# A depthwise convolution of 31 taps: two of its eight tiles moved from the matrix engine to the vector engine

## The diff under test

Tiles 0 and 1 are no longer convolved on PE. DVE computes them as 31 taps each, in place in `CV` (`cv_tap`): a multiply by the first tap with the bias added, then 30 multiply-adds. The 62 steps are a background generator, the two tiles by turns, started after round 0's unit a; the units of the conformer take four steps a tile, and seven are written behind each remaining convolution on PE. Tiles 0 and 1 need no spread and no `WD`; their taps are laid out plainly by the host. `U` has six rows (tiles 6 and 7 take rows 2 and 3), so the waits on earlier spreads shrink, and `AB` becomes an alias of `SGM`. The sum over tiles starts with tiles 2 and 3 and takes tiles 0 and 1 after tile 5. `pace` is set to 0 behind the conformer's norm and to 1.45 behind its last whole convolution.

```diff
-    m.U, m.UX, m.CV, m.AB, m.SGM, m.taps = phase(
-        ("U", [P, 4, 576], F32), ("UX", [P, 2, 4, 2, 576], F32),
-        ("CV", [P, KT, 512], F32), ("AB", [P, 2, 512], F32), ("SGM", [P, 2, 512], F32),
+    m.U, m.UX, m.CV, m.SGM, m.taps = phase(
+        ("U", [P, 6, 576], F32), ("UX", [P, 2, 4, 2, 576], F32),
+        ("CV", [P, KT, 512], F32), ("SGM", [P, 2, 512], F32),
         ("taps", [P, KT, 4, 8], F32))
+    m.AB = m.SGM
...
     s = p.norm(512, ("gs", layer, 0), (layer, 0))
     x = ("xn", s, 0, 512)
+    p.pace = 0.0
...
     def convolve(k):
         p.do("cv_conv", k, *p.bank())
-        p.do("cv_total", k)
+        if k > 2:
+            p.do("cv_total", k, k - 1)
+
+    def two_on_vector():
+        for j in range(31):
+            for k in range(2):
+                p.do("cv_tap", k, j)
+                yield True
...
-            elif t == 1:
+            elif t == 1 and c:
                 p.do("cv_spread", c)
-            if t == 1:
+            if t == 1 and c:
                 p.do("cv_taps", 2 * c)
                 if c < 3:
                     p.do("cv_taps", 2 * c + 1)
 
-        p.linear("cv_w1_2", 0, 0, KT, 1024 + c * 256, 256, x, evac_g, outer=c == 0,
+        p.linear("cv_w1_2", 0, 0, KT, 1024 + c * 256, 256, x, evac_g, adv=4, outer=c == 0,
                  streams=None if c else (0, 1))
-        p.linear("cv_w1_2", 0, 0, KT, c * 256, 256, x, evac_a)
+        p.linear("cv_w1_2", 0, 0, KT, c * 256, 256, x, evac_a, adv=4)
+        if c == 0:
+            p.background.append(two_on_vector())
         for k in (2 * c - 2, 2 * c - 1):
-            if k >= 0:
+            if k >= 2:
                 if k == KT - 4:
                     p.do("tables", LNEXP)
                 convolve(k)
+                p.advance(7)
                 if k == KT - 3:
                     p.do("cv_taps", KT - 1)
+    p.drain()
+    p.pace = 1.45
+    p.do("cv_total", 0, KT - 3)
+    p.do("cv_total", 1, 0)
     p.flush()
...
+def rows_of(k):
+
+    return k if k < 6 else k - 4
...
     def cv_a(k, t, b, u):
-        w.wait_ge(("acc", b, u), ("cv_s", k), "cv_pads", ("ux", k // 2 - 2) if k >= 4 else None)
+        w.wait_ge(("acc", b, u), ("cv_s", k), "cv_pads", ("ux", 1) if k >= 6 else None)
...
     def cv_taps(k):
-        w.wait_ge("taps", "consts", ("conv", k - 2) if k >= 2 else None)
+        w.wait_ge("taps", "consts", ("conv", k - 2) if k >= 4 else None)
...
+    def cv_tap(k, j):
+        out = m.CV[:, k, :].rearrange("p (s t) -> p s t", s=2)
+        rows = m.U[:, k, :].rearrange("p (s t) -> p s t", s=2)[:, :, j:j + S]
+        taps = m.taps[:, k, :, :].rearrange("p g j -> p (g j)")
+        if j == 0:
+            w.wait_ge("taps", "params", "cv_pads", ("cv_u", k))
+            e.tensor_scalar(out, rows, taps[:, 0:1], param(m, "cv_dwb_2", k), ALU.mult, ALU.add).then_inc(
+                *dve.says(("cv_tap", k, j)))
+            return
+        w.wait_ge(("cv_tap", k, j - 1))
+        e.scalar_tensor_tensor(out=out, in0=rows, scalar=taps[:, j:j + 1], in1=out, op0=ALU.mult, op1=ALU.add).then_inc(
+            *dve.says(("cv_tap", k, j), ("cv_sum", k) if j == 30 else None))
+
+    def cv_total(k, other):
+        w.wait_ge(("cv_sum", k), ("cv_sum", 2) if k == 3 else ("cv_add", other))
+        e.tensor_tensor(m.SA[:, :], m.CV[:, 2, :] if k == 3 else m.SA[:, :], m.CV[:, k, :], ALU.add).then_inc(
+            *dve.says(("cv_add", k)))
...
     def cv_spread(c):
 
-        w.wait_ge(("cv_u", 2 * c + 1), ("conv", 2 * c - 3) if c >= 2 else None)
+        w.wait_ge(("cv_u", 2 * c + 1))
...
+    arrays["taps"][:, 0:2] = taps[:, 0:256].reshape(32, 2, P).transpose(2, 1, 0).reshape(P, 2, 4, 8)
```

More of the change, by code:

```diff
@@ L1325, in spread_one @@
         e.dma_start(m.UX[32 * i:32 * i + 32, k // 2 % 2, g, k % 2, 0:572],
-                    m.U[32 * g:32 * g + 32, k % 4, i:i + 572]).then_inc(*signal.says((name, k)))
+                    m.U[32 * g:32 * g + 32, rows_of(k), i:i + 572]).then_inc(*signal.says((name, k)))
 def sync(e, w, m, p, T, sig):
@@ L2318, in cv_a @@
     def cv_a(k, t, b, u):
-        w.wait_ge(("acc", b, u), ("cv_s", k), "cv_pads", ("ux", k // 2 - 2) if k >= 4 else None)
+        w.wait_ge(("acc", b, u), ("cv_s", k), "cv_pads", ("ux", 1) if k >= 6 else None)
         e.scalar_tensor_tensor(
-            out=m.U[:, k % 4, :].rearrange("p (s t) -> p s t", s=2)[:, :, 15:271],
+            out=m.U[:, rows_of(k), :].rearrange("p (s t) -> p s t", s=2)[:, :, 15:271],
             in0=m.ps[b].rearrange("p (s t) -> p s t", s=2), scalar=param(m, "cv_b1_2", k),
@@ L2331, in cv_taps @@
             *dve.says(("wd", k)))
[L2333 to L2337, removed]
+    def cv_tap(k, j):
[14 more added lines that the diff above has]
+            *dve.says(("cv_add", k)))
     def cv_add_part(i):
         at = slice(i * S, (i + 1) * S)
-        w.wait_ge(("cv_sum", KT - 2, i), ("cv_add", KT - 3))
+        w.wait_ge(("cv_sum", KT - 2, i), ("cv_add", 1))
         e.tensor_tensor(m.SA[:, at], m.SA[:, at], m.CV[:, KT - 2, at], ALU.add).then_inc(
@@ L2417, in vector @@
         "na_scores": na_scores, "na_softmax": na_softmax, "na_ctx_scores": na_ctx_scores, "na_turn": na_turn,
-        "na_mix": na_mix, "cv_a": cv_a, "cv_taps": cv_taps, "cv_total": cv_total, "cv_add_part": cv_add_part, "cv_center_part": cv_center_part,
+        "na_mix": na_mix, "cv_a": cv_a, "cv_taps": cv_taps, "cv_tap": cv_tap, "cv_total": cv_total, "cv_add_part": cv_add_part, "cv_center_part": cv_center_part,
         "cv_norm_part": cv_norm_part, "cv_silu_part": cv_silu_part, "sc_v": sc_v, "sc_conv": sc_conv, "sc_b": sc_b, "sc_halves": sc_halves, "mlp_up": mlp_up,
@@ L2487, in cv_spread @@
                 e.dma_start(m.UX[32 * i:32 * i + 32, c % 2, g, :, 0:572],
-                            m.U[32 * g:32 * g + 32, 2 * (c % 2):2 * (c % 2) + 2, i:i + 572]).then_inc(
+                            m.U[32 * g:32 * g + 32, 2 * c:2 * c + 2, i:i + 572]).then_inc(
                     *sig[f"ux{c % 2}"].says(("ux", c)))
```

## The computation

```python
mod_l = (silu_c @ mod_w[i] + mod_b[i]).reshape(b, N_MOD, 1, D_MODEL)
...
m_l = modulate(rmsnorm(x, norm2_g[i]), mod_l[:, 3], mod_l[:, 4])
x = x + mod_l[:, 5] * sq_relu_mlp(m_l, mlp_w1[i], mlp_w2[i])
```

```python
u = h @ w1 + b1
a, g = jnp.split(u, 2, axis=-1)
u = a * jax.nn.sigmoid(g)
u = dwconv(u, dw) + dwb            # 31 taps for each channel
u = jax.nn.silu(layernorm(u, ln_g, ln_b))
return u @ w2 + b2
```

## Baseline

| | |
|---|---|
| runs, median (lowest to highest) | 2990.13 us (2978.36 to 2990.96), 3 runs |
| profiled execution, its own time | 2982.12 us |
| span of the profiled execution | 2980.3 us |
| mean granted clock of PE | 0.99 of full speed |
| busy share PE, DVE, ACT, POOL | 97%, 67%, 40%, 12% |

### Its profile

The page is one execution under the profiler, slowest core; times in us unless marked ns, Lnnn a source line. Parts: engine busy times, 40 slices in busy tenths (PEclk is TensorE's granted clock), DMA queues, the critical chain, the costliest instruction groups (busy, mean ns, idle before and its releaser), DMA issues.

```text
span 2980.3 us, 43521 instructions
## 1 busy us (share of the span) xinstructions
PE 2892.8 (97%) x18080; PEld 2527.0 (85%) x18080; DVE 2006.0 (67%) x3284; ACT 1201.3 (40%) x1993; POOL 352.5 (12%) x542
## 2 busy tenths in 40 slices
PE   8999999889999999999999999999999999998998
PEld 7999999889997778888866888888888888876898
DVE  7776877668655567777744677777777777544665
ACT  5444444554544444222414532223243222433543
POOL 0000000000023210000231100010010000243000
PEclk9999999999999999999999999999999999999999
DMA  7444675347555425555473355454545555555453
GB/s 246 164 163 149 219 240 185 123 157 250 188 121 90 73 50 156 164 168 164 133 195 90 98 161 168 160 166 132 161 128 163 162 163 169 117 93 81 142 184 128
DMA packets 362277, 451.85 MB, mean 152 GB/s; under 512 B 12656, under 2 KB 332432, under 8 KB 362080
## 3 DMA queue, kind: packets, MB, share of 16 engines
q1 hardware_dynamic: 326976, 329.83, 34.5%
q0 software_dynamic: 34944, 118.65, 16.9%
q10 hardware_dynamic: 160, 0.59, 0.1%
HBM read 438.60 MB, written 1.05 MB: 148 GB/s over the span
## 4 chain that ended last, share of the span: by engine, by line
PE 84%; DVE 9%; ACT 5%; issue 1%; DMA 1%; POOL 0%; DVEq 0%; SPq 0%; ACTq 0%
PE ps L1391 23%; PE ps L1392 23%; PE ps L1406 23%; DVE lo L1996 3%; PE ps L1430 2%; PE ps L1439 1%; PE ps L1431 1%; PE ps L1594 1%; DVE NB L2027 1%; PE ps L1581 1%; PE ps L1403 1%; ACT hi L1666 1%; PE ps L1387 1%; PE ps L1569 1%; PE ps L1388 1%
## 5 line engine op out<-in xcount | busy, mean ns | idle before, releaser
L1996 DVE TENSOR_TENSOR lo<-raw,hi 128x1024 fp32r<-128x1024 f32 (+1 forms) x626 | 741.4, 1225 | 247.8 <-ACT hi L1666 246.7
L1391 PE MATMUL ps<-XN,hi 128*128 128x256 f32 (+1 forms) x2784 | 862.9, 331 | 5.8 <-DVE SO L2260 3.8
L1392 PE MATMUL ps<-XN,hi 128*128 128x256 f32 (+1 forms) x2784 | 854.6, 328 | 0.0
L1666 ACT ACTIVATE hi<-raw 128x1024 fp32r<-128x1024 f32 (+1 forms) x626 | 620.7, 1040 | 437.6 <-PE ps L1406 417.1
L1391 PEld LDWEIGHTS ps<-XN,hi 128*128 128x128 f32 x2784 | 530.7, 191 | 70.4 <-issue 13.0
L1392 PEld LDWEIGHTS ps<-XN,hi 128*128 128x128 f32 x2784 | 530.9, 191 | 44.6
L2072 DVE CUSTOM_DVE_ANT_0 MX<-MW,C 128x1024 bf16<-128x1024 f32 x384 | 477.2, 1243 | 133.5 <-DMA MW<-in_mod_w 126.8
L1406 PE MATMUL ps<-XN,lo 128*128 128x256 f32 (+1 forms) x2752 | 511.6, 328 | 0.0
L1406 PEld LDWEIGHTS ps<-XN,lo 128*128 128x128 f32 x2752 | 424.4, 191 | 45.6
L1391 PE MATMUL ps<-H,hi 128*128 128x512 f32 (+1 forms) x1072 | 367.1, 355 | 0.0
L1392 PE MATMUL ps<-H,hi 128*128 128x512 f32 (+1 forms) x1072 | 366.5, 354 | 0.0
(11 more groups left out here) (265 smaller groups left out, 3539.2 us busy)
## 6 DMA issues: line engine op xcount, KB each, us to landing
raw<-in_mlp_w SPq DMA_DIRECT2D x128, 1024.0 KB, 5.3
MW<-in_mod_w POOLq DMA_DIRECT2D x192, 512.0 KB, 3.8
raw<-in_ffn_w_in SPq DMA_DIRECT2D x44, 1024.0 KB, 5.3
raw<-in_attn_w_in SPq DMA_DIRECT2D x36, 1024.0 KB, 4.9
raw<-in_na_wqkv SPq DMA_DIRECT2D x24, 1024.0 KB, 5.0
raw<-in_ffn_w_out SPq DMA_DIRECT2D x16, 1024.0 KB, 5.1
raw<-in_mlstm_w_in SPq DMA_DIRECT2D x12, 1024.0 KB, 5.3
raw<-in_cv_w SPq DMA_DIRECT2D x12, 1024.0 KB, 6.4
```

The lines of the kernel that those rows point to most:

```text
L1391: e.matmul(out, whi, xhi, start=first, stop=False)
L1392: e.matmul(out, whi, xlo, start=False, stop=False)
L1666: e.activation(hi[:, a:b], raw[:, a:b], ACT.Copy).then_inc(*high.says(("hi", j, i)))
L1996: e.tensor_tensor(lo[:, a:b], raw[:, a:b], hi[:, a:b].bitcast(F32), ALU.subtract).then_inc(*low.says(("lo", j, i), ("spent", j) if i else ...
```

## Measured

The edit cost 0.87% of the run time.

The changed kernel takes **3010.06 us** (median of 4 runs, 3007.10 to 3010.47) against 2990.55 for the kernel before (4 runs beside it, 2978.36 to 2991.34): **1.0087 times as long, 95% interval 1.0070 to 1.0103**. It is slower. The profiled execution took 3010.47 us with a span of 3008.7, 28.4 more than the span before. By the medians it is 19.5 more.

A forecast was written before the change was run, and what follows sets the result against it. PE, busy 97% of the span, was taken as the bound. The terms -13.9 + 0.5 + 35.7 + 1.0 gave +23.3 us: 3005.4 on the profiled execution, 3013.4 on the median, forecast the middle, 3009, range 2997 to 3023.

The forecast's parts named there:

- two convolutions leave PE: Conformer rounds: PE is busy throughout, so removing one pair of convolutions saves its full length, -13.87 us.
- tile 7's spread comes late: Round 3: the spread for tile 7's convolution lands late and stalls PE 0 to 1.6 us, taken as 0.5.
- six conditions in a row: Conformer-to-MLP border: conditions 82 to 87 forced ahead of the first scaling, PE idle, +35.7 us (35.4 to 43).
- lower clock behind the stall: MLP start: after 35 us idle PE restarts at the lower clock, 0 to 2 us, taken as 1.
- later conditions, denser: After condition 88: three more conditions at 1.45 over 870 us beside busy PE cost nothing, bounds -2 and +2.
- The taps: Conformer on DVE: 62 taps at 0.70 us each (0.66 to 0.73), 43 us in all, spread beside PE work.
- the margin of `lo`: Round 2: DVE delivers the `lo` halves before PE wants them, no stall, about 1 us to spare.
- The cover: Rival: the six conditions get done while PE still works in the conformer, giving 2968.7 us; chance 0.07.
- DVE did not become the bound: Rival: DVE bounds rounds 2 and 3, tile 7's spread 1 to 5 us late; 3009.4 profiled, 3017 median; chance 0.12.
- No load was slow: Rival: one of the five forced loads takes 11.1 us, adding 7.4; 3012.8 profiled, 3021 median; chance 0.08.

The follow-up runs named there:

- The rate alone: Kernel before with only the two pace lines (0, then 1.45) added, all eight tiles still convolved on PE: 3023.58 us, 1.0131 of the kernel before.
- two buffers: Changed kernel with conditions 83, 85 and 87 loaded into a second buffer, loads running two ahead: 2997.37 us, 1.0045 of the kernel before.
- The nine placed: Changed kernel with nine conditions hand-placed in the conformer, then rate 1.38 and credit 0.97: 2971.71 us, 0.9955 of the kernel before.
- the kernel with six placed: Changed kernel with conditions 82 to 87 written by hand into the conformer: 2974.14 us, 0.9968 of the kernel before; run again 2976.03 us, 0.9977.
- the taps alone: Changed kernel without its two pace lines, so 1.38 runs through the conformer: 2982.12 us, 0.9996 of the kernel before.

## Afterwards

### Why the prediction was right or wrong

The forecast was +23.3 us; 27.5 is what its terms measured in the profile. Sign and range held. That 3009.0 lies so near to the median of 3010.06 owes something to its base, midway between two heights of the kernel before; on the profiled execution alone the sum gave 3005.4, and its span after grew by 28.4. By its steps:

| step | predicted | measured |
|---|---|---|
| two convolutions leave PE | -13.87 | -13.94 (conformer up to the conditions, against the same stretch before) |
| tile 7's spread comes late | +0.5 (0 to 1.6) | 0 |
| six conditions in a row | +35.7 (35.4 to 43) | +36.47 |
| lower clock behind the stall | +1.0 (0 to 2) | +0.6 |
| later conditions, denser | 0 (-2 to +2) | +4.35 (2.49 + 2.46, less the 0.6 of the clock) |

**The pair** went with its full length, as the full windows of PE had it.

**The taps** were priced at 0.70, between 0.66 and 0.73. They stand 0.66 apart (six from 1492.10 in 4.06 us, each 0.75 long: 5 x 0.66 + 0.75). The upper bound was a misreading: 0.73 is the mean of two unlike distances in the kernel before, as the second of the two multiply-adds in the earlier trace rows shows by itself:

```profile
2156.46 0.75 DVE L2380 SCALAR_TENSOR_TENSOR CO<-UP,PV,CO 128x512 f32<-128x512 f32 x1
```

It waits for the one just ahead and starts 0.79 behind its start at 2155.67; the multiply behind it waits for neither and follows after 0.67 (2157.13). A tap that had to wait for its forerunner would so have cost 0.79, and it is the turns of the two tiles that give 0.66.

At 0.66 instead of 0.70 the 15 taps behind the waiting layout took 0.6 us less than forecast (15 x 0.04), and the margin of `lo` was 1.6 instead of 1.0: DVE had its first half at about 1558.0, PE came to it at 1559.60. Of the rule on "The DRAIN you can't avoid" in the Trainium skill (VectorE: DVE Perf Modes) the prediction weighed only the half by which the pipe must empty first, 0.77 a tap. The same section of the Trainium skill adds that an operation which nothing holds starts earlier. The trace agrees with both halves: the waiting multiply-add at 2156.46 starts 0.04 behind its forerunner's end, while a tap, which waits only for the one before the last, starts 0.09 before its forerunner ends.

**The spread of tile 7** was not late: both parts of the convolution stand on the chain 8.83 us apart (1580.89 and 1589.72), as in the kernel before. SP's 16 issues took 11.26 us, 0.64 more than in the earlier trace rows, but the landings 2.8 at the median and 4.5 at most, against 4.4 and 5.9, and with the quicker taps they began earlier.

**The six conditions** stood where and as long as forecast. The first period is 7.25 us instead of 6.55, since its second reduction took 1.63 and its load 4.03; the other four are 6.45 to 6.60, and the end with the closing 3.07. The rate alone confirmed the size, two buffers what it is made of. For the load, the Trainium skill (DMA: Bandwidth & Descriptors, "Anatomy of one DMA") gives 3.2 us, an estimate from its figures; the five loads on the chain took 3.63 to 4.03, and the row was the better guide.

**The clock.** Products start 0.21 apart from 1695.76 until 1704.73, behind 35 us of idling, and 0.12 later; the granted clock of these 9 us is 0.50, the lower level of 1.2 GHz. But most of that time PE would have waited for DVE's scaling: the second block of late products (1710.68) starts 16.08 us behind the first scaling, against 15.49 before.

**The step that failed is "Later"**: three conditions more were put down as nothing, since they are spread over 870 us beside a busy PE. The sum of DVE's work was right and does not matter. What counts is which steps a condition stands ahead of. At the end of a module DVE's residuals are on the path; a condition that waits there for its load delays them, and PE with them. The nine placed, with the old rate and credit, took that loss away to 0.1 us. Of the 4.35 us, 1.84 are the wait at the end of MLP 1, 0.67 that at the end of the short convolution, and 1.76 the lower clock there, which is not shown to come from the order. For the same reason the loss of one order is not fixed: the kernel with six placed lost 1.96 and 2.58 in one profile, 3.30 and 0.46 in the other. Its waits for the sums are 1.8 to 1.9 and 0.7 in both; the clock fell at the end of MLP 1 in one (0.83 over the last 10 us) and in the short convolution in the other.

**The rivals.** The cover was not there, as the six stand behind the residual. DVE did not become the bound, though it was full in round 2; it does where the conditions stay in the rounds, as with the taps alone. No load was slow: the longest of the five waits was 4.35 us.

### What to carry to other kernels

Ahead of stopping work that a planner spreads out, count what the next point of use still needs, and price the rest as a chain: here six times one buffer's turn of load and reductions, not six times the work. Setting a rate to 0 was needed where DVE was full and dear at the border; work that doesn't fit a uniform rate can be placed in the idle gaps that the timeline of the receiving engine shows. A denser background is free only if none of its waits falls ahead of steps that the busiest engine is about to need, above all those that close a module, so look at the order there, not at the sum.

### What the runs showed of the hardware beyond that

A reduction on DVE and a sum on POOL do not run beside each other here: the one that starts later waits for the other. In the nine profiles 82 reductions take 1.63 to 2.22 us instead of 1.21 to 1.23. Each of them started inside a sum on POOL, and each ended 1.08 to 1.09 us behind the end of that sum. One is the second of the six, at 1659.39 (1.63 us; POOL's sum ran from 1658.74 for 1.20); another is the one at 2037.88 that makes the residuals late (1.91 us; POOL's sum from 2037.42 for 1.28). A reduction that already runs when a sum starts keeps its length (1.22 at 1658.13), and the sum takes longer: that of 1.20 us took 0.73 where no reduction ran (1651.78).

Executions differ where nothing was changed: the first scaling of layer 0 starts at 783.1 to 789.0 us in these nine profiles. A stretch between two norms repeats far better where PE never waits and its clock stays up: MLP 2 has 353.33 or 353.34 us in all nine. Where PE waits it does not: in layer 3's attention, whose steps are the same everywhere, PE waits 19 to 20 us, its clock is 0.94 to 0.96, and the stretch differs by 3.3 us. So stretches tell more of a change than spans do, if the clock is compared with them.
